# A gated delta rule's chunk inverse: 16x16 blocks inverted on VectorE by way of HBM, doubling from there on TensorE

## The chip, the core and the metric

One core of a Trainium2 chip runs the whole program: five engines (PE is TensorE, DVE is VectorE, ACT is ScalarE, POOL is GpSimd, SP is SyncE, which here only issues DMAs), each with its own instruction queue that is worked off strictly in order, and semaphores between them. SBUF and PSUM have 128 partitions. The metric is the time of one execution on the device in microseconds; the median of the runs shown is the kernel's time. Everything is float32.

## The reference, cut to what matters

Four transformer layers in two blocks. The change touches one mixer of the third layer, a gated delta rule that is run forwards and backwards over 512 tokens (context and latent) in chunks of 128, for 16 value heads on 8 key heads:

```python
gcum = cumsum(gc)                                            # per head, within a chunk of c = 128
decay = exp(where(tri, gcum[:, None] - gcum[None, :], -inf))
kk = einsum('id,jd->ij', kc, kc)
m = where(strict, bc[:, None] * kk * decay, 0.0)
sol = triangular_solve(eye + m, rhs, lower=True, unit_diagonal=True)   # the inverse of I + m
u, w = sol[:, :DN_HEAD_V], sol[:, DN_HEAD_V:]
v_new = u - w @ s
o = (qc * exp(gcum)[:, None]) @ s + (qc @ kc.T * decay) @ v_new
s = s * exp(gcum[-1]) + (kc * exp(gcum[-1] - gcum)[:, None]).T @ v_new
```

So each chunk needs a 128x128 decay matrix per head and direction, two key products, the inverse of a unit triangular 128x128 matrix, and then a recurrence over the state `s`.

## The kernel before, in words

Weights stream through a ring of four 1 MB slots in SBUF (`load`, L1079, on SP). The third layer starts with the query, key and value projection; then comes the **delta stage** (`pe_delta`, `act_delta`, `pool_delta`, `dve_delta`, `sp_delta`, loops at L1426, L1720, L1888, L1972, L1691), during which nothing is streamed and the ring's 8192 columns hold the stage's own tiles; the gate projection (L230 from `pe_z`) follows.

There are 16 **problems** x = 4i + c: group i of four value heads, chunk c of four, both directions at once (lanes d = 0 and 1). A problem's inverse is made first, without the state, and used one or two steps later. Step s runs from -2 to 15 and holds three things, interleaved by hand in each engine's queue:

- the *recurrence* of problem s: state times keys (`pe_state_keys` L1589, `dve_state_in` L2142), the keys turned (`pe_key_turn` L1602) and scaled (`act_tails` L1856), new values (`pe_new_values` L1616, `act_new_values` L1868), queries (`pe_queries` L1628; their decay rows are loaded by SP at L1700 and multiplied by `pool_queries` L1937), output (`pe_out` L1639), next state (`pe_state_next` L1647, `dve_state_next` L2168). At c = 0 there is no state yet, so no state keys and no queries; at c = 3 no next state.
- the upper *levels* 3 to 6 of the inverse of problem a = s + 1. The inverse is built by doubling: with blocks of size 2^level inverted, a level multiplies M by them from one side (`pe_left` L1560), masks the product (`dve_left` L2093), transposes the other blocks (`act_mixed` L1841, `pe_turn` L1569, `act_turned` L1847), multiplies (`pe_right` L1578) and adds the result in (`dve_right` L2101). Each level waits for the one before.
- for problem n = s + 2 everything ahead of that: the decay exponents as a product of masks on TensorE (`pool_gates` L1906, `pe_decays` L1521, two products of 512 columns), their exponential (`act_decays`), the mask (`pool_masks` L1926), the key products (`pe_keys` L1538 and L1539), M (`dve_keys` L2109 to L2118), its transpose (`pe_turn_keys` L1547, `act_turned_keys`), level 0 (`dve_first`) and levels 1 and 2.

The order of the work is what is written in the loops; every hand-over is a counting semaphore (`then_inc`, `wait_ge`). SP's part of the stage is 24 loads of 256 KB (two in each step with c above 0), each issued after the output of the step before.

Of the kernel before, what the change touches and what calls it, by code (L numbers as in the profile page):

```python
# [40 lines left out]
LEVELS = 7  # L41
# [56 lines left out]
def build_program(nc, t, out, BLOCKS=2):  # L98

    ctx = ExitStack()  # L100
    with ctx:
# [6 lines left out]
        decays = nc.dram_tensor("decays", (128, 128), F32, kind="Internal").ap()  # L108
        ring = sb("ring", RING * CHUNK)
# [964 lines left out]
        def _(sp):  # L1074
# [22 lines left out]
            if second:  # L1097
# [7 lines left out]
                sp.wait_ge(second.S2["yp1"], LEV * DELTA_STEPS // 2)  # L1105
# [114 lines left out]
CD = _offsets([("tri0", 128), ("tri1", 128), ("strict0", 128), ("strict1", 128), ("pair", LEVELS * 128)])  # L1220
# [15 lines left out]
LEV = LEVELS - 1  # L1236
# [16 lines left out]
class SecondBlock:  # L1253


    def __init__(self, b):
# [3 lines left out]
        self.kst = b["sb"]("kst", 1024)  # L1260
        self.S2 = b["sems"]("""loaded_c2 arena_free ab_psum ab_ln ab_in g_ready gc_psum gc_ready
            l_sq l_sum l_rinv l_done v_psum_t v_copied
            turned_g decays_out
            gs gm ec em kk bl mt mc di id rc0 rc1 tt0 tt1 lt0 lt1
            yp0 yp1 yr0 yr1 up0 up1 dn0 dn1
# [9 lines left out]
    def views(self):  # L1275
# [5 lines left out]
        ring, small, rows, rinv = (self.b[n] for n in ("ring", "small", "rows", "rinv"))  # L1281
        self.AT = [[ring[:, 1024 * n + 512 * d:1024 * n + 512 * d + 512] for d in range(2)] for n in range(3)]
        self.DT = [ring[:, 3072 + 1024 * n:4096 + 1024 * n] for n in range(3)]
        self.M = [ring[:, 6144 + 1024 * n:7168 + 1024 * n] for n in range(2)]
# [3 lines left out]
        self.Y = [rows[:, :], rinv[:, :]]  # L1288
        self.LT = [self.kst[:, 512 * n:512 * (n + 1)] for n in range(2)]
        self.S, self.R, self.QE, self.KTL = ([area(24576 + 1024 * n + 512 * d, 512) for d in range(2)] for n in range(4))  # L1290
        self.tail = [[small[:, 48 + 8 * n + 4 * d:52 + 8 * n + 4 * d] for d in range(2)] for n in range(3)]
        g = self.gates
        self.g_, self.beta, self.gcum, self.begn, self.t1, self.t2 = (
            g[:, 128 * n:128 * (n + 1)].rearrange("p (t h) -> p t h", t=4) for n in range(6))
        self.el = self.t1
# [4 lines left out]
    def strict(self, d):  # L1300
        return self.c2[:, CD[f"strict{d}"]:CD[f"strict{d}"] + 128]

    def pair(self, level):
        return self.c2[:, CD["pair"] + 128 * level:CD["pair"] + 128 * (level + 1)]
# [8 lines left out]

    def mixed_ones(self, tile, first):

        return bass.AP(tensor=tile.tensor, offset=tile.offset + first,
                       ap=[list(tile.ap[0]), [256, 4], [4, 64], [3 - 2 * first, 2]])

    def mixed_lanes(self, tile):

        return bass.AP(tensor=tile.tensor, offset=tile.offset + 1, ap=[list(tile.ap[0]), [256, 4], [4, 64], [1, 2]])
# [361 lines left out]
    def sp_delta(self, sp):  # L1683
# [7 lines left out]
        for s in range(DELTA_STEPS):  # L1691
            i, c = divmod(s, 4)
            if c == 0:
                continue
# [1482 lines left out]
```

## Time and profile before

| | us |
|---|---|
| runs (3), median | 3128.74 |
| lowest, highest | 3119.36, 3128.99 |
| profiled execution: span | 3124.0 |
| delta stage on TensorE, first to last of its products | 1539.8 to 1999.4 |

The profiled execution's own time outside the span isn't listed; its span is 4.7 us below the median. The page's first part gives the busy time of each engine, the timeline each instruction (or a run of equal ones) with its start in us from the span's start, its length and the idle time ahead of it with what ended it. A matmul of 128x128 in float32 stands in the records as two, so "x8" of `pe_left` are the products of four heads; a transpose stands as one. Back-to-back matmuls overlap in the records, so what one group costs TensorE is the distance from its start to the next group's start.

### The profile page before, as it was taken

What the parts mean: (1) busy time and instruction counts of PE and PEld (TensorE: products, weight loads), DVE (VectorE), ACT (ScalarE), POOL (GpSimd) and SP (SyncE); (2) the same over time, 40 slices, a digit from 0 to 9 for tenths busy, and PEclk for the clock granted to TensorE, in tenths of its full rate; (3) what the DMA queues carried; (4) which work ended last, traced back from release to release, by engine and by line L of the source; (5) the groups of instructions that cost most, each with busy time, mean ns of one, the idle gap of its engine ahead of it and who ended that gap; (6) DMA issues with size and microseconds to landing.
All of it is one profiled execution on the core that took longest, in us unless ns stands there. A gap on an engine that the chain in (4) does not pass through costs nothing.

```text
span 3124.0 us, 39229 instructions
## 1 busy us (share of the span) xinstructions
PE 2994.7 (96%) x15545; PEld 2337.4 (75%) x15545; DVE 1396.2 (45%) x2271; ACT 714.2 (23%) x1336; POOL 623.6 (20%) x497
## 2 busy tenths in 40 slices
PE   7999999999999999999889999989999999999999
PEld 3565488887666888544488988878688887698888
DVE  2245478753244332455456666575454222223100
ACT  1134121100332330333244444321100001321100
POOL 1000145443000000000122322244355441020000
PEclk9999999999999999999999999999999999999999
DMA  7446222223436444433100000222122223111443
GB/s 295 173 158 243 94 82 94 81 95 104 133 128 227 164 148 148 188 135 148 62 8 13 16 15 15 82 80 81 68 90 86 84 92 125 69 41 54 148 148 108
DMA packets 51952, 337.66 MB, mean 108 GB/s; under 512 B 6448, under 2 KB 8112, under 8 KB 12752
## 3 DMA queue, kind: packets, MB, share of 16 engines
q1 hardware_dynamic: 47088, 323.05, 28.5%
q10 hardware_dynamic: 3120, 7.14, 0.6%
q0 software_dynamic: 1584, 5.21, 0.5%
q8 instruction: 116, 1.90, 0.2%
q14 instruction: 44, 0.36, 0.0%
HBM read 334.26 MB, written 1.11 MB: 107 GB/s over the span
## 4 chain that ended last, share of the span: by engine, by line
PE 82%; issue 10%; DVE 3%; ACT 2%; DVEq 1%; DMA 1%; POOL 0%; POOLq 0%; ACTq 0%; SPq 0%
PE psum L2694 28%; PE psum L230 21%; PE psum L355 3%; PE psum L1578 3%; PE psum L264 3%; PE psum L660 3%; PE psum L1560 3%; PE psum L2250 2%; PE psum L1569 1%; PE psum L490 1%; PE psum L517 1%; ACT h_sb L1045 1%; PE psum L1616 1%; PE psum L1521 1%; PE psum L1639 1%
## 5 line engine op out<-in xcount | busy, mean ns | idle before, releaser
L230 PE MATMUL psum<-h_sb,ring 128*128 128x256 f32 (+1 forms) x2400 | 728.6, 464 | 18.7 <-ACT h_sb L1045 18.7
L230 PEld LDWEIGHTS psum<-h_sb,ring 128*128 128x128 f32 x2400 | 456.2, 192 | 278.9 <-issue 223.5
L2694 PE MATMUL psum<-arena,ring 128*128 128x256 f32 x1688 | 383.2, 379 | 0.2 <-DVE arena L2757 0.2
L2694 PEld LDWEIGHTS psum<-arena,ring 128*128 128x128 f32 x1688 | 320.6, 190 | 44.2 <-DVE arena L2757 0.6
L2694 PE MATMUL psum<-arena,c 128*128 128x256 f32 x1080 | 249.0, 379 | 0.0
L230 PE MATMUL psum<-arena,ring 128*128 128x256 f32 x992 | 220.9, 386 | 9.4 <-DVE arena L1015 4.7
L2694 PEld LDWEIGHTS psum<-arena,c 128*128 128x128 f32 x1080 | 205.1, 190 | 29.7 <-issue 1.9
L1906 POOL TENSOR_TENSOR ring<-c,gates 128x512 f32<-128x512 f32 x32 | 32.6, 1041 | 950.9 <-PE psum L264 735.0
L230 PEld LDWEIGHTS psum<-arena,ring 128*128 128x128 f32 x992 | 192.5, 194 | 37.8 <-DVE arena L1015 5.1
L2694 PE MATMUL psum<-h_sb,ring 128*128 128x256 f32 x688 | 155.7, 379 | 8.6 <-DVE kst L2773 8.6
L2709 POOL TENSOR_TENSOR rows<-ring 128x512 f32<-128x512 f32 (+1 forms) x39 | 52.9, 1356 | 553.1 <-DVE arena L2737 334.7
L2723 ACT COPY kst<-psum 128x256 f32<-128x256 f32 x55 | 20.3, 369 | 612.9 <-PE psum L2694 583.9
L2694 PEld LDWEIGHTS psum<-h_sb,ring 128*128 128x128 f32 x688 | 130.5, 190 | 28.6 <-issue 11.1
L1953 DVE SCALAR_TENSOR_TENSOR arena<-psum,vec,arena 128x508 f32<-128x508 f32 (+1 forms) x128 | 95.6, 748 | 113.6 <-ACT arena L1712 106.1
L472 DVE SCALAR_TENSOR_TENSOR x_sb<-psum,mods,x_sb 128x256 f32<-128x256 f32 x48 | 22.5, 482 | 239.5 <-PE psum L230 190.0
L355 PE MATMUL psum<-ring,h_sb 128*128 128x256 f32 x512 | 117.5, 389 | 10.4 <-ACT h_sb L1045 10.4
L264 PE MATMUL psum<-ring,silu_w 128*32 128x256 f32 x1536 | 107.9, 410 | 18.4 <-DMA ring<-in_stream 11.6
L2711 POOL TENSOR_TENSOR ring<-ring 128x512 f32<-128x512 f32 (+1 forms) x79 | 122.3, 1548 | 14.6 <-issue 4.0
L355 PEld LDWEIGHTS psum<-ring,h_sb 128*128 128x128 f32 x512 | 97.4, 193 | 31.9 <-issue 11.7
L2713 POOL TENSOR_TENSOR c<-ring 128x512 f32<-128x512 f32 (+1 forms) x79 | 113.0, 1430 | 11.2
L1560 PE MATMUL psum<-ring 128*128 128x128 f32 x768 | 105.3, 278 | 7.3 <-DVE ring L2101 6.6
L264 PEld LDWEIGHTS psum<-ring,silu_w 128*32 128x32 f32 x1536 | 43.5, 115 | 89.8 <-issue 47.4
(321 smaller groups left out, 4388.7 us busy)
## 6 DMA issues: line engine op xcount, KB each, us to landing
ring<-in_stream SPq DMA_DIRECT2D x302, 1024.0 KB, 4.8
arena<-decays SPq DMA_DIRECT2D x24, 256.0 KB, 3.6
x_sb<-in_x ACTq DMA_DIRECT2D x1, 2048.0 KB, 19.1
arena<-in_rpb POOLq DMA_DIRECT2D x32, 64.0 KB, 8.1
arena<-in_c POOLq DMA_DIRECT2D x1, 1120.0 KB, 9.7
x_sb<-in_ctx ACTq DMA_DIRECT2D x1, 1024.0 KB, 10.0
c<-in_c ACTq DMA_DIRECT2D x1, 1024.0 KB, 4.9
out<-x_sb POOLq DMA_DIRECT2D x1, 1024.0 KB, 5.0
```

Of the source, the lines that this page charges most:

```text
L230: ins = pe.matmul(out_ap, lhs(k), rhs(k), start=first and k == 0, stop=last and k == nk - 1)
L264: ins = pe.matmul(bank(7)[32 * j:32 * (j + 1), 0:256], silu[:, a // (2 * ADA_CHUNKS), k, ADA_ROWS - 2 - 2 * q:2 * ADA_ROWS - 2 - 2 * q], w ...
L355: ins = pe.matmul(bank(rho % 4)[:, tt * 256:(tt + 1) * 256], h[:, k, tok:tok + 128], w[:, slot, k, :], start=k == 0, stop=k == KT - 1)
L660: ins = pe.matmul(bank(rho % 4)[:, 0:tok], w[:, n % RING, k, rho % 2 * 128:(rho % 2 + 1) * 128], y[:, k, 0:tok], start=first and k == ks[0 ...
L1560: ins = pe.matmul(self.part(self.b["bank"](2 * p), n), self.part(self.M[p], n), self.mixed(self.DT[x % 3], level, 1, n), start=True, stop= ...
L1578: ins = pe.matmul(self.part(self.b["bank"](2 * p + 1), n), self.part(self.LT[p], n), self.part(self.Y[p], n), start=True, stop=True)
L1953: ins = dve.scalar_tensor_tensor(z[:, :, lo:hi], u[:, :, lo + shift:hi + shift], b["v"]("dn_conv", 1, 20 * j + 5 * q + 2 + shift), z[:, :, ...
L2250: ins = pe.matmul(bank(rho % 2)[:, tt * 256:(tt + 1) * 256], h[:, k, tok:tok + 128], w[:, (n0 + c) % RING, k, :], start=k == 0, stop=k == ...
L2694: ins = pe.matmul(dst, self.seven_weights(n, i, k, nk), self.seven_moving(x, sums, i, k, nk), start=first and j == 0 and k == 0, stop=last ...
L2709: pool.tensor_tensor(s3, a11, a21, ALU.subtract)
L2711: pool.tensor_tensor(a21, a21, a22, ALU.add)
L2713: pool.tensor_tensor(s2, a21, a11, ALU.subtract)
```

## The change

The inverse now starts from 16x16 blocks. VectorE inverts all of them for two problems at a time (a *batch*), one block to a partition: 2 lanes x 4 heads x 8 blocks is 64 partitions for one problem. To get there, the transposed and the plain M of each problem are written to HBM by SP, and their diagonal blocks are read back, one to a partition; the inverses go out to HBM and come back spread over the tokens, where GpSimd places them in the tile DT. TensorE then does levels 4, 5 and 6 alone.

The decay exponents are no longer products on TensorE: the cumulated gates are written to HBM once, SP loads them as rows (`sum_rows`), GpSimd adds a bar of zeros and -1e30, ScalarE takes the exponential with the own gate as its bias. Problems run four steps ahead (`LEAD` = 4, steps -4 to 15), so the tiles for decays become five and for M four; Y and LT become single. The transposes of the last four value heads move ahead of the loop. In a step the key products and `dve_keys` stand in the first half of the queues and the block inverse, in even steps from -2 to 12, in the second; `pe_queries`, `pe_out`, `act_new_values` and `dve_state_in` are split by lane. SP's queue now holds all of this in one order: per step the rows, the query rows, in even steps the inverses out and in, then the keys out and the blocks in. The lines below are the core; the lines that go are shown only where a line in the same place takes over, and the old versions of these functions stand above.

```diff
+BASE = 16
+LEVEL0 = 4
+LEV = LEVELS - LEVEL0
+LEAD = 4
+KEYS_PITCH = 128 // BASE * (BASE * 128 + BASE)
...
-        for s in range(-2, DELTA_STEPS):
-            if s == -1:
-                for hv in range(12, DN_HEADS):
-                    self.pe_turn_v(pe, hv)
+        for hv in range(12, DN_HEADS):
+            self.pe_turn_v(pe, hv)
+        for s in range(-LEAD, DELTA_STEPS):
-            a, n = self.problem(s + 1), self.problem(s + 2)
+            a, n = self.problem(s + 1), self.problem(s + LEAD)
             c = s % 4 if s >= 0 else None
-            if n is not None:
-                self.pe_decays(pe, n)
-            if a is not None:
-                self.pe_left(pe, a, 3)
             if c is not None and c > 0:
                 self.pe_state_keys(pe, s, 0)
             if a is not None:
-                self.pe_turn(pe, a, 3)
+                self.pe_left(pe, a, 4)
             if c is not None and c > 0:
                 self.pe_state_keys(pe, s, 1)
-            if a is not None:
-                self.pe_right(pe, a, 3)
...
                 self.pe_turn_keys(pe, n)
             if a is not None:
                 self.pe_turn(pe, a, 5)
+            if c is not None and c > 0:
+                self.pe_queries(pe, s, 1)
             if a is not None:
                 self.pe_right(pe, a, 5)
+            if c is not None:
+                self.pe_out(pe, s, 0)
             if a is not None:
                 self.pe_left(pe, a, 6)
+            if c is not None:
+                self.pe_out(pe, s, 1)
...
+        def keys_out(x, lane, tile):
+            dst = bass.AP(tensor=keys_d.tensor, offset=(2 * x + lane) * 4 * KEYS_PITCH,
+                          ap=[[128, 128], [KEYS_PITCH, 4], [1, 128]])
+            sp.dma_start(dst, self.heads(tile)).then_inc(T["keys_out"], 16)
+        def own_blocks(x, lane):
+            src = bass.AP(tensor=keys_d.tensor, offset=(2 * x + lane) * 4 * KEYS_PITCH,
+                          ap=[[BASE * 128 + BASE, 32], [128, BASE], [1, BASE]])
+            at = 64 * lane + 32 * (x % 2)
+            dst = self.inv[at:at + 32, :].rearrange("p (r i) -> p r i", r=BASE)
+            sp.dma_start(dst, src).then_inc(T["blocks"], 16)
...
+        sp.wait_ge(self.b["S"]["products"], 2 * self.b["sched"]["2z"][0])
+        for x in range(5):
+            sum_rows(x)
+        for s in range(-LEAD, DELTA_STEPS):
+            n = self.problem(s + LEAD)
+            if s > 0:
+                for d in range(2):
                     sp.wait_ge(T[f"op{d}"], s)
-                row = 32 * ORDER[d][c] + 16 * d + 4 * i
-                src = bass.AP(tensor=rows.tensor, offset=128 * row, ap=[[0, 128], [1, 512]])
-                sp.dma_start(self.QE[d], src).then_inc(T["qd"], 16)
+                if n is not None:
+                    sum_rows(n)
+                if s % 4 > 0:
+                    for d in range(2):
+                        sp.dma_start(self.QE[d], row_of(rows, s, d)).then_inc(T["qd"], 16)
+            m = self.batch(s)
+            if m is not None:
+                sp.wait_ge(T["inv"], m + 1)
+                for lane, tile in enumerate((self.inv, self.inv_turned)):
+                    dst = bass.AP(tensor=inv_d.tensor, offset=(128 * m + 32 * lane) * 256, ap=[[64 * 256, 2], [256, 32], [1, 256]])
+                    sp.dma_start(dst, tile[64 * lane:64 * lane + 64, :]).then_inc(T["inv_out"], 16)
+                sp.wait_ge(T["inv_out"], 32 * (m + 1))
+                for x in (2 * m, 2 * m + 1):
+                    if x > 1:
+                        sp.wait_ge(T["id"], x - 1)
+                    src = bass.AP(tensor=inv_d.tensor, offset=(128 * m + 64 * (x % 2)) * 256, ap=[[BASE, 128], [8 * 256, 8], [1, BASE]])
+                    if x % 2:
+                        sp.wait_ge(T["inv_in"], 16 * x)
+                    sp.dma_start(self.E[x % 2].rearrange("p (h i) -> p h i", h=8), src).then_inc(T["inv_in"], 16)
+            if n is not None:
+                sp.wait_ge(T["kr"], 2 * n + 2)
+                keys_out(n, 0, self.LTK)
+                sp.wait_ge(T["keys_out"], 32 * n + 16)
+                own_blocks(n, 0)
+                sp.wait_ge(T["mc"], n + 1)
+                keys_out(n, 1, self.M[n % 4])
+                sp.wait_ge(T["keys_out"], 32 * (n + 1))
+                own_blocks(n, 1)
...
+        return s // 2 + 1 if s % 2 == 0 and -2 <= s < DELTA_STEPS - 2 else None
...
+    def act_decays(self, act, x, d):
+        T = self.S2
+        i, c = divmod(x, 4)
+        act.wait_ge(T["barred"], 2 * x + d + 1)
+        for n in range(4):
+            hv = 16 * d + 4 * i + n
+            part = self.part(self.AT[x % 5][d], n)
+            ins = act.activation(part, part, ACT.Exp, bias=self.ngcum[:, ORDER[d][c], hv:hv + 1])
+        ins.then_inc(T["ec"], 1)
...
+    def pool_bars(self, pool, x):
+        T, spread = self.S2, self.b["spread"]
+        pool.wait_ge(T[f"rows{x % 5}"], 32 * (x // 5 + 1))
+            sums = self.heads(self.AT[x % 5][d])
+            pool.tensor_tensor(sums, sums, spread(self.bar(d), 4, 1), ALU.add).then_inc(T["barred"], 1)
...
+    def pool_inverse(self, pool, x):
+        T, spread = self.S2, self.b["spread"]
+        pool.wait_ge(T["inv_in"], 16 * (x + 1))
+        if x > 2:
+            for d in range(2):
+                pool.wait_ge(T[f"vn{d}"], x - 2)
+        own = spread(spread(self.own_block, 4, 1), BASE, 3)
+        dst = self.DT[x % 3].rearrange("p (h b i d) -> p h b i d", h=4, b=8, d=2)
+        src = self.E[x % 2].rearrange("p (d h i) -> p d h i", d=2, h=4)
+            ins = pool.tensor_tensor(dst[:, :, :, :, d], spread(src[:, d], 8, 2), own, ALU.mult)
+        ins.then_inc(T["id"], 1)
...
+            if c is not None and c > 0:
+                self.dve_state_in(dve, s, 0)
             if n is not None:
                 self.dve_keys(dve, n, 0)
             if a is not None:
             if n is not None:
                 self.dve_keys(dve, n, 1)
+                self.dve_left(dve, a, 5)
+            if m is not None:
+                self.dve_inverse_fours(dve, m)
+            if m is not None:
+                self.dve_inverse_eights(dve)
             if a is not None:
+            if m is not None:
+                self.dve_inverse_last(dve)
+            if c is not None and c % 2:
+                self.dve_out(dve, s)
...
+        dve.wait_ge(T["ec"], 2 * x + d + 1)
+        dve.tensor_copy(self.tail[x % 5][d], self.heads(decays)[:, :, LAST[d]])
+        if d == 0 and x > 0:
+            dve.wait_ge(T["mt"], x)
+            dve.wait_ge(T["keys_out"], 32 * x - 16)
...
+        if d == 1:
+            dve.tensor_tensor(self.LTK, self.LTK, self.tmp, ALU.add)
+        dve.tensor_tensor(at, at, self.b["spread"](kq, 2, 2), ALU.mult).then_inc(T["kr"], 1)
...
+    def dve_inverse_fours(self, dve, m):
+        T = self.S2
+        dve.wait_ge(T["blocks"], 64 * (m + 1))
+        if m > 0:
+            dve.wait_ge(T["inv_out"], 32 * m)
+        dve.tensor_tensor(self.inv, self.inv, self.c2[:, CD["upper"]:CD["upper"] + BASE * BASE], ALU.mult)
         dve.drain()
-        lanes = self.M[p].rearrange("p (n d) -> p n d", d=2)
-        dve.tensor_tensor(self.LT[p], lanes[:, :, 0], lanes[:, :, 1], ALU.add)
-        dve.tensor_tensor(dt, self.mixed_lanes(self.M[p]), self.head_pairs(self.pair(0)), ALU.mult)
-        dve.drain().then_inc(T["bl"], 1)
-        dve.tensor_tensor(dt, self.head_pairs(self.b["ident"][:, :]), dt, ALU.subtract).then_inc(T["di"], 1)
-
-    def dve_state_in(self, dve, s):
+        dve.memset(self.inv_at(0, (BASE + 1, BASE)), 1.0)
+        for at, row, col, shape in ((2, (1, (68, 4), (0, 2)), (18, (68, 4), (1, 2)), ((68, 4), (1, 2))),
+                                    (3, (2, (68, 4), (16, 2)), (35, (68, 4), (0, 2)), ((68, 4), (16, 2)))):
+            new = self.half[:, 0:8].rearrange("p (q c) -> p q c", q=4)
+            dve.tensor_tensor(new, self.inv_at(*row), self.inv_at(*col), ALU.mult)
+            dve.drain()
+            dst = self.inv_at(at, *shape)
+            dve.tensor_tensor(dst, dst, new, ALU.add)
+            dve.drain()
...
+        n, cells = len(tops), size * size
+        wide = self.tmp[:, 0:n * cells * size].rearrange("p (a k) -> p a k", k=size)
+        half = self.half[:, 0:n * cells]
+        for side in range(2):
+            for q, top in enumerate(tops):
+                corner = top + size
+                out = wide[:, q * cells:(q + 1) * cells, :].rearrange("p (a b) k -> p a b k", a=size)
+                if side == 0:
+                    rows = self.inv_at(top, (BASE, size), (0, size), (1, size))
+                    cols = self.inv_at(corner, (0, size), (1, size), (BASE, size))
+                else:
+                    rows = self.b["spread"](half[:, q * cells:(q + 1) * cells].rearrange("p (a k) -> p a k", a=size), size, 2)
+                    cols = self.inv_at(top + size * (BASE + 1), (0, size), (1, size), (BASE, size))
+                dve.tensor_tensor(out, rows, cols, ALU.mult)
+            dve.drain()
+            if side == 0:
+                dve.tensor_reduce(half, wide, AX.X, ALU.add)
+            else:
+                for q, top in enumerate(tops):
+                    out = wide[:, q * cells:(q + 1) * cells, :].rearrange("p (a b) k -> p a b k", a=size)
+                    dve.tensor_reduce(self.inv_at(top + size, (BASE, size), (1, size)), out, AX.X, ALU.add)
+            dve.drain()
+    def dve_inverse_eights(self, dve):
+        self.dve_inverse_pairs(dve, 4, (0, 8 * (BASE + 1)))
+    def dve_inverse_last(self, dve):
+        self.dve_inverse_pairs(dve, 8, (0,))
+        turned = self.inv_turned[64:128, :].rearrange("p (r c) -> p r c", r=BASE)
+        dve.tensor_copy(turned, self.inv[64:128, :].rearrange("p (c r) -> p r c", r=BASE))
+        dve.drain().then_inc(self.S2["inv"], 1)
```

## Rows read from the trace of the kernel before

**Rows 1.** The page, first part: busy time, share of the span and instructions of each engine

```profile
PE 2994.7 (96%) x15545; PEld 2337.4 (75%) x15545; DVE 1396.2 (45%) x2271; ACT 714.2 (23%) x1336; POOL 623.6 (20%) x497
```

**Rows 2.** Windows, one step of the delta stage: length, busy of each engine, clock, DMA

```profile
1617.00:1644.00 27.00, 27.00 (x228) 25.92 (x227) 18.70 (x44) 12.42 (x30) 7.91 (x9) 1.00 0.08 21
```

**Rows 3.** Timeline, TensorE late in step 1, and where step 3 begins: start, length, work

```profile
1640.84 1.08 PE L1560 MATMUL psum<-ring 128*128 128x128 f32 x8
1641.76 0.60 PE L1569 MATMUL psum<-ident,kst 128*128 128x128 f32 x4
1642.19 1.06 PE L1647 MATMUL psum<-arena 128*128 128x128 f32 x8
1643.12 1.13 PE L1578 MATMUL psum<-rinv,kst 128*128 128x128 f32 x8
1644.09 1.88 PE L1521 MATMUL psum<-ring,c 128*128 128x512 f32 x4
1645.81 1.07 PE L1560 MATMUL psum<-ring 128*128 128x128 f32 x8
...
1671.37 1.88 PE L1521 MATMUL psum<-ring,c 128*128 128x512 f32 x4
```

**Rows 4.** Timeline before step 0: one level of the inverse with nothing beside it

```profile
1560.30 1.18 PE L1560 MATMUL psum<-ring 128*128 128x128 f32 x8 [0.78 <-DVE ring L2101]
1561.32 0.60 PE L1569 MATMUL psum<-ident,kst 128*128 128x128 f32 x4
1562.68 1.13 PE L1578 MATMUL psum<-rows,kst 128*128 128x128 f32 x8 [0.77 <-ACT kst L1847]
1563.85 0.69 DVE L2101 TENSOR_TENSOR ring<-ring,psum 128x512 f32<-128x512 f32 x1 [1.64 <-PE psum L1578]
```

**Rows 5.** Timeline, VectorE: a small chain before step 0, and two kinds of step 2

```profile
1564.78 0.17 DVE L1065 TENSOR_SCALAR amul<-mods 128x16 f32<-128x16 f32 x1
1565.03 0.18 DVE L1067 TENSOR_TENSOR amul<-amul,vec 128x16 f32<-128x16 f32 x1
...
1651.04 1.13 DVE L2113 SCALAR_TENSOR_TENSOR ring<-psum,gates,ring 128x128 f32<-128x128 f32 x4
...
1652.24 0.69 DVE L2118 TENSOR_TENSOR ring<-ring,psum 128x512 f32<-128x512 f32 x1
```

**Rows 6.** Timeline, GpSimd and ScalarE in steps 1 and 2

```profile
1639.76 2.81 POOL L1937 TENSOR_TENSOR arena<-arena 128x256 f32<-128x256 f32 x4
...
1646.77 2.51 POOL L1926 TENSOR_TENSOR ring<-rows,c 128x512 f32<-128x512 f32 x2 [3.61 <-ACT rows L1825]
...
1654.65 2.18 ACT L1868 ACTIVATE arena<-psum,gates 128x128 f32<-128x128 f32 x8 [0.36 <-PE psum L1616]
```

**Rows 7.** DMAs: L1700 (SP's issue in ns, landing in us), and the write of `decays`

```profile
L1700 SPq DMA_DIRECT2D arena<-decays x24: 319/320/434, 1545.4 to 1985.1; - x24
...
DMA to landing us min/median/max: 3.0/3.6/5.5
...
decays<-gates SPq DMA_DIRECT2D x1, 64.0 KB, 6.2
```

**Rows 8.** L1124 from 776 us: 16 DMAs of 64 KB in 256-byte pieces, issued together

```profile
DMA to landing us min/median/max: 2.2/7.1/10.1
```

**Rows 9.** TensorE after 7.67 us of idleness, and its granted clock just then (windows)

```profile
1552.90 1.11 PE L1547 MATMUL psum<-ident,kst 128*128 128x128 f32 x4 [7.67 <-DVEq L2131]
...
1553.00:1555.00 2.00, 1.32 (x5) 0.92 (x6) 0.63 (x1) 0.94 (x2) 0.00 (x0) 0.50 0.00 0
```

**Rows 10.** Timeline: the stage's first row loads, steps 14 and 15, the gate projection

```profile
1545.40 0.80 SPq L1700 DMA_DIRECT2D arena<-decays  x2
...
1970.52 1.17 PE L1560 MATMUL psum<-ring 128*128 128x128 f32 x8 [0.81 <-DVE ring L2101]
...
1991.02 1.06 PE L1589 MATMUL psum<-arena 128*128 128x128 f32 x8
...
1999.40 13.90 PE L230 MATMUL psum<-h_sb,ring 128*128 128x512 f32 x32
```

More of the change, by code:

```diff
@@ L1104, in _ @@
                 load(None, z0)
-                sp.wait_ge(second.S2["yp1"], LEV * DELTA_STEPS // 2)
+                for d in range(2):
+                    sp.wait_ge(second.S2[f"vn{d}"], DELTA_STEPS)
                 load(None, z0 + 1)
@@ L1235 @@
 SEVEN2_SUMS = OUT0_SUMS + 8
-LEV = LEVELS - 1
 def plan_second(plan):
@@ L1561, in pe_left @@
                             self.mixed(self.DT[x % 3], level, 1, n), start=True, stop=True)
-        ins.then_inc(T[f"yp{p}"], 1)
+        ins.then_inc(T["yp"], 1)
     def pe_turn(self, pe, x, level):
-        T, p, e = self.S2, x % 2, x // 2
-        pe.wait_ge(T[f"rc{p}"], LEV * e + level)
+        T = self.S2
+        pe.wait_ge(T["rc"], LEV * x + level - LEVEL0 + 1)
         for n in range(4):
-            ins = pe.transpose(self.part(self.b["bank"](2 * p + 1), n), self.part(self.LT[p], n), self.b["ident"][:, :])
@@ L1570, in pe_turn @@
-        ins.then_inc(T[f"tt{p}"], 1)
+            ins = pe.transpose(self.part(self.b["bank"](1), n), self.part(self.LT, n), self.b["ident"][:, :])
+        ins.then_inc(T["tt"], 1)
     def pe_right(self, pe, x, level):
-        T, p, e = self.S2, x % 2, x // 2
-        pe.wait_ge(T[f"yr{p}"], LEV * e + level)
-        pe.wait_ge(T[f"lt{p}"], LEV * e + level)
+        T = self.S2
+        pe.wait_ge(T["yr"], LEV * x + level - LEVEL0 + 1)
+        pe.wait_ge(T["lt"], LEV * x + level - LEVEL0 + 1)
@@ L1881, in pool_delta @@
     def pool_delta(self, pool):
-        T = self.S2
-        z0 = self.b["sched"]["2z"][0]
-        pool.wait_ge(T["l_done"], 1)
-        pool.wait_ge(self.b["S"]["products"], 2 * (z0 - 2))
-        self.pool_gates(pool, 0)
-        pool.wait_ge(self.b["S"]["products"], 2 * z0)
-        for s in range(-2, DELTA_STEPS):
-            n, m, q = self.problem(s + 2), self.problem(s + 3), self.problem(s + 1)
+        for s in range(-LEAD, DELTA_STEPS):
+            n, m = self.problem(s + LEAD), self.problem(s + 2)
@@ L2111, in dve_keys @@
         for n in range(4):
             hv = 16 * d + 4 * i + n
-            dve.scalar_tensor_tensor(self.lane(self.M[p], d, n), self.part(src, n // 2),
-                                     self.beta[:, ORDER[d][c], hv:hv + 1], self.part(decays, n), ALU.mult, ALU.mult)
+            dve.scalar_tensor_tensor(self.part(self.LTK if d == 0 else self.tmp, n), self.part(src, n // 2),
+                                     self.nbeta[:, ORDER[d][c], hv:hv + 1], self.part(decays, n), ALU.mult, ALU.mult)
```

382 lines of the change are left out of this document (159 added, 223 removed).

## The prediction, made blind

> **What bounds the kernel now.** I read the page's first part, then the stage of the change by windows, then one step of it by the timeline. TensorE is busy 96% of the span [rows 1]; in the delta stage a window as long as a step has 27.00 us of its 27.00 us busy, beside 18.70 of VectorE, 12.42 of ScalarE and 7.91 of GpSimd [rows 2]. So TensorE's queue sets a step. From start to start [rows 3]: the decay products L1521 cost 1.72 us (1644.09 to 1645.81), a level's left product 0.92, its transpose 0.43, its right product 0.97, and the whole step, from 1644.09 to 1671.37, 27.28 us. A level with nothing beside it takes 1560.30 to 1564.54, 4.24 us, of which TensorE works 2.3: the rest are hand-overs to ScalarE and VectorE [rows 4].
>
> **What goes.** Per step the decay products and three levels of six: 1.72 + 3 x 2.32 = 8.7 us of TensorE, so a full step's queue would be 18.6 us. Were TensorE still the bound, four steps would cost 4 x 18.6 less what c = 0 and c = 3 lack (5.4) = 69 us, and 16 steps 276.
>
> **What comes, VectorE.** Four scaled products cost 1.13 us and a 512-column pass 0.69 [rows 5]; a small operation with its drain I take at 0.25 (0.17 to 0.18 busy there, plus the drain). `dve_keys` of both lanes: 2 x (0.2 + 1.13 + 0.69) + 0.69 for the new addition = 4.7. A batch's inverse: fours 0.45 for 256 columns, 0.15 and four small ones, 1.6; eights some seven small ones, 1.75; the last four passes of 512 columns with drains and a turned copy of 256, 3.5. Together 6.9 in every second step, an estimate between 4.5 (the same columns without drains) and 9. Beside it stand per step six mask or add passes (4.1), state in and state next (2.3 each), and the output in odd steps (1.4): some 20 us in an even step, 15 in an odd one. That alone would be no new bound. ScalarE gains eight exponentials (2.2, as L1868 [rows 6]) and loses six copies and one wide exponential: nothing. GpSimd: bars 2.5, placing 2.5, queries 2.8 [rows 6] against some 20 us: nothing by itself.
>
> **What comes, SP's queue.** This is the step that decides. SP works in order, and a `wait_ge` holds back every DMA behind it. Before, it only loaded query rows in this stage. Now, from the moment VectorE signals a batch's inverse (**I**), SP must, one after the other: write the inverses (2 issues) and wait for the landing; read problem 2m and wait; read 2m + 1; write the keys of n and wait; read blocks; write the second lane and wait; read blocks; and only then issue the rows of problem n + 1. Those rows go through GpSimd's bar and ScalarE's exponential to `dve_keys` of the next, odd step, where VectorE and (with `act_turned` behind `act_decays`) ScalarE and TensorE stand in line behind them. The decays ready is the **gate G**. After G, VectorE still has to make that problem's keys, finish the odd step, and reach the next inverse in the even step's second half, whose blocks come from keys made behind G. So I to G to the next I is a closed round over two steps, and its length is the period.
>
> *I to G.* An issue is 0.32; a load of 256 KB lands in 3.0 to 5.5, median 3.6; the write of `decays` took 6.2, behind weight loads [rows 7]; 64 KB in 256-byte pieces land in 2.2 when first in line, 7.1 in the middle, 10.1 behind others [rows 8]. No row shows 64-byte pieces (1024 to a read of the inverses) or a write in a quiet queue. I take 3.6 for every landing, as the quiet load of the same stage is nearest, 4.5 for the read in 64-byte pieces (between 2.2 and 7.1), and 1.0 to 1.5 for pieces queued ahead. Inverses out 0.64 + 3.6 = 4.2; in 0.32 + 4.5 = 4.8; second read issued, keys out 0.64 + 3.6 + 1.5 = 5.7; blocks, keys out 0.64 + 3.6 + 1.0 = 5.2; blocks, rows 0.96 + 3.6 + 1.0 = 5.6; bar 1.25, exponentials 1.1: **28 us**. Ends: all landings at their shortest (2.2 and 3.0) 19; at 6.2, 7.1 and 5.5 for the rows, 37.
>
> *G to I.* VectorE's own work there: keys twice 9.4, ten level passes 6.9, state next 2.3, output 1.4, state in 2.3, inverse 6.9 = 29. It doesn't run through: levels 5 and 6 of the odd step leave it waiting some 6 us (each level is 4.24, of which it works 1.4, and little else is left to fill it), and the even step's rows, issued behind the odd step's keys, come some 2.5 us after VectorE could take them. **37.5 us**, ends 29 and 40.5.
>
> Period 65.5 us for two steps, 32.8 a step where it was 27.3, and no engine is near full in it. One rule of the Trainium skill speaks for less: "DMA: Bandwidth & Descriptors", section "Anatomy of one DMA", puts a DMA at about 2.0 us and its bytes at 436 GB/s, which by my estimate makes 64 KB 2.2 and 256 KB 2.6. The five landings would then sum to 12 us where I have 22.4 with what queues, and the period to 55. By it the kernel would end about where it does now, the edge of the second rival below. The trace's quiet loads of 256 KB take 3.0 at least and 3.6 in the middle [rows 7], not 2.6.
>
> **The sum.** The profiled run's time, 3124.0, is 4.7 below the median. Before step 0: rows are issued at 1545.4 [rows 10] and land by 1549.6, bars, exponentials and keys end 1556.9; the four key writes of problems 0 and 1 follow each other (4.0 + 3 x 5.2) to 1576.6, their blocks land 1581.5, the first inverse ends 1588.4. The inverse's way out and in and the keys of problem 2 (20.3), then those of 3 and their blocks (15.3) lead to 1624, and the inverse of step 0, with two levels in between, ends near 1636. Six rounds from there to the inverse of step 12, the last 6 us shorter, because no keys are left to make: 1636 + 393 - 6 = 2023. Then the query rows of step 13 come behind the inverses (15.1), queries on GpSimd 1.4, the rest of step 13 some 10, step 14 as before less a level (1991.02 - 1970.52 - 4.24 = 16.3), step 15 as before 8.4 [rows 10]: 51. The gate projection would start at 2074 where it started at 1999.4 [rows 10]: +75 us, so **3124 + 75 + 4.7 = 3204**. The next load z0 still waits on new values of problem 14 and lands ahead; z0 + 1 now waits for problem 15's, at most 1 us late: nothing. The last heads' transposes (0.43 each) run while the first rows load: nothing.
>
> **The rivals.**
> - *TensorE stays the bound.* 16 steps at 276, from 1619, less 4 without keys: 1891, 108 us early, 3020. It needs a round of 37 us; the lowest sum of the rows is 19 + 29 = 48. It stays only if SP's order doesn't hold as I read it, that is, if the change doesn't do what its loops say. Chance 0.05.
> - *Short landings* (the other side). All landings 2.2 and 3.0 and half of VectorE's waits filled: round 19 + 33 = 52, start 18 us earlier and end 7 earlier, so 1618 + 312 - 6 + 44 = 1968: -31, 3098. The price of a landing decides: each 1 us on all five moves 6 rounds by 30 us, and break-even is a round near 56. For it: the stage leaves the DMA queues nearly empty [rows 2]. Against: the pieces are 4 to 32 times smaller than those of rows 7. Chance 0.17, about 0.1 of it below -0.3%.
> - *Cold TensorE.* After 7.67 us of idleness four transposes took 1.11 us against 0.60, with a granted clock of 0.50, the 1.2 GHz level [rows 9 and 3]. Every round has such idleness ahead of G; new values and levels 4 and 5 behind it at half speed add some 3 us to a round: 6 x 3 = 18, 3222. "TensorE: Matmul & The Clock Gate" in the Trainium skill, section "What's actually happening", says the same, that the array is throttled by default and activity lifts it; the row agrees. Chance 0.17.
> - *Long landings.* Round 40.5 + 37 = 77, end 10 later: +160 or so, 3288. For it: rows 8 under load. Chance 0.08.
>
> **Chances and range.** The forecast's own range, rounds of 60 to 72 us, is 3165 to 3245, with the remaining 0.53. Left out below 3090 are TensorE's rival and half of the short end, above 3285 half of the long one. A difference of 0.3% (9 us) is about what a measurement of this kernel can tell from none: faster 0.15, same 0.06, slower 0.79.
>
> **What would show it.** In the changed kernel's timeline: gaps on TensorE once in two steps at `pe_right` of level 4, ended by ScalarE, behind bars on GpSimd that wait for a DMA; starts of `dve_inverse_last` 60 to 70 us apart; SP's issues strung out behind landings. It would be wrong if keys and rows landed within 2 to 3 us, or if step lengths alternated little. A busy share of TensorE near 60% in the stage would speak for the round, one near 95% for the first rival.

## The result, and the profile after

The changed kernel takes 3167.1 us, median of four runs (3158.9 to 3185.3), against 3124.1 for the kernel before on the same chip (four runs, 3118.5 to 3129.0): a ratio of 1.0141 [1.0105, 1.0178], **43 us slower**. The forecast was 3204, with 3165 to 3245 as its own range and 3090 to 3285 as the outer one. The profiled execution has a span of 3156.7, 10.4 below the kernel's median. In it the gate projection starts at 2030.8, where it started at 1999.4 before [rows 10], so 31.4 of its 32.7 us lie in the delta stage.

The page, first part and the slices of TensorE's busy share and granted clock (against [rows 1]):

```profile
PE 2898.4 (92%) x14521; PEld 2259.9 (72%) x14521; DVE 1363.9 (43%) x2289; ACT 684.1 (22%) x1352; POOL 612.8 (19%) x481
...
PE   7999999998999999999667667899999999999999
...
PEclk8999999999999999999778878999999999999999
```

TensorE has 96 us less to do and the program is longer. Its busy share falls in slices 20 to 26, around the delta stage, and the granted clock in slices 20 to 25. Windows over three rounds of that stage, each from one signal of a batch inverse to the next (two steps; columns as in [rows 2]):

```profile
1627.70:1686.80 59.10, 43.55 (x328) 42.27 (x328) 32.44 (x84) 22.24 (x64) 14.57 (x16) 0.86 0.26 61
1686.80:1745.20 58.40, 38.95 (x280) 37.52 (x280) 28.94 (x74) 22.20 (x64) 11.79 (x12) 0.82 0.21 53
1745.20:1804.00 58.80, 42.40 (x328) 41.09 (x328) 32.73 (x84) 22.21 (x64) 14.57 (x16) 0.85 0.25 61
```

Where one step had 27.00 of 27.00 us of TensorE busy [rows 2], two steps now have 39 to 44 of 59, VectorE has 29 to 33, and the 16 transfer engines are used at a quarter. Over a whole round no engine is full. That leaves an order in which each waits for the next, and the timeline shows it. SP's issues of the round from 1686.76 (start, length of the issue):

```profile
1686.76 0.51 SPq L1706 DMA_DIRECT2D inv_d<-blk  x1
1687.31 0.48 SPq L1706 DMA_DIRECT2D inv_d<-vec  x1
1691.99 0.37 SPq L1714 DMA_DIRECT2D c<-inv_d  x1
1694.24 0.38 SPq L1714 DMA_DIRECT2D gates<-inv_d  x1
1694.67 0.57 SPq L1674 DMA_DIRECT2D keys_d<-kst  x1
1697.18 0.33 SPq L1681 DMA_DIRECT2D blk<-keys_d  x1
1697.55 0.49 SPq L1674 DMA_DIRECT2D keys_d<-c  x1
1700.54 0.32 SPq L1681 DMA_DIRECT2D blk<-keys_d  x1
1700.97 0.91 SPq L1669 DMA_DIRECT2D ring<-gsums  x2
...
1745.22 0.49 SPq L1706 DMA_DIRECT2D inv_d<-blk  x1
```

VectorE has signalled when SP's first write is issued, at 1686.76 (**I** of the prediction). SP stands still four times before it issues the rows of the odd step's problem at 1700.97. GpSimd, ScalarE and TensorE of the same round:

```profile
1694.25 2.06 POOL L1937 TENSOR_TENSOR ring<-c,small 128x512 f32<-128x512 f32 x2 [20.63 <-DMA c<-inv_d]
1705.83 2.48 POOL L1924 TENSOR_TENSOR ring<-ring,c 128x512 f32<-128x512 f32 x2 [9.52 <-DMA ring<-gsums]
...
1707.13 1.28 ACT L1850 ACTIVATE ring<-ring,gates 128x128 f32<-128x128 f32 x4 [10.14 <-POOL ring L1924]
...
1696.45 2.04 PE L1533 MATMUL psum<-ring,silu_w 128*128 128x128 f32 x8 [7.31 <-POOL ring L1937]
...
1709.02 2.05 PE L1551 MATMUL psum<-rows,kst 128*128 128x128 f32 x8 [6.15 <-ACT kst L1875]
```

TensorE waits twice in the odd step: 7.31 us for the inverse that comes back through memory, then 6.15 us at the right product of level 4. That one is behind ScalarE's copy L1875, which stands behind the exponentials L1850, which waited 10.14 us for bars, which waited 9.52 us for the rows. The first exponentials end at 1708.41 (**G**), 21.65 us behind I; the next I is 36.8 us behind G. The two halves of the round are unlike. Windows from I to G and from G to the next I:

```profile
1686.76:1708.41 21.65, 7.57 (x48) 7.22 (x48) 5.61 (x18) 1.93 (x6) 4.64 (x5) 0.73 0.35 89
1708.41:1745.22 36.81, 31.38 (x232) 30.31 (x232) 23.33 (x56) 20.27 (x59) 7.15 (x8) 0.88 0.12 31
```

From I to G TensorE has 7.6 of 21.65 us busy; from G to the next I it has 31.4 of 36.8, and 35.7 of 37.6 in the round before. The mean of the round hides that TensorE is near full in its second half.

### The profile page after: what moved, and what is told of

Its sections match the earlier page's. It is cut to its first block, busy times and chain, and to the rows that moved or that the text cites. A ratio compares the mean times of both kernels' runs of the same rounds, so it can differ in the third digit from the quotient of the medians.

```text
span 3156.7 us, 37412 instructions
## 1 busy us (share of the span) xinstructions
PE 2898.4 (92%) x14521; PEld 2259.9 (72%) x14521; DVE 1363.9 (43%) x2289; ACT 684.1 (22%) x1352; POOL 612.8 (19%) x481
## 4 chain that ended last, share of the span: by engine, by line
PE 73%; issue 11%; DVE 5%; DMA 5%; ACT 3%; DVEq 1%; POOL 1%; SPq 0%; POOLq 0%; ACTq 0%
PE psum L2752 28%; PE psum L233 21%; PE psum L358 3%; PE psum L267 3%; PE psum L663 3%; PE psum L2308 2%; PE psum L493 1%; PE psum L1551 1%; DMA inv_d<-vec 1%; PE psum L520 1%; DMA ring<-in_stream 1%; DMA ring<-gsums 1%; ACT h_sb L1048 1%; PE psum L2409 1%; PE psum L505 1%
## 5 line engine op out<-in xcount | busy, mean ns | idle before, releaser
L1924 POOL TENSOR_TENSOR ring<-ring,c 128x512 f32<-128x512 f32 x32 | 39.9, 1269 | 886.4 <-DMA ring<-gsums 886.4
L1551 PE MATMUL psum<-rows,kst 128*128 128x128 f32 x384 | 60.9, 308 | 50.5 <-ACT kst L1875 50.0
```

Of the source, the lines that this page charges most:

```text
L1551: ins = pe.matmul(self.part(self.b["bank"](1), n), self.part(self.LT, n), self.part(self.Y, n), start=True, stop=True)
L1924: pool.tensor_tensor(sums, sums, spread(self.bar(d), 4, 1), ALU.add).then_inc(T["barred"], 1)
```

## The experiments

All are edits of the changed kernel and are compared, like it, with runs of the kernel before on their own chip. The theory is the prediction's: a round closed through SP's order, I to G to the next I, sets the stage. The rivals: VectorE's added work sets it; the transfers as such do; TensorE's lower clock does. Six rounds are measured in each profiled execution from the second signal of an inverse to the eighth. They show what an edit does more closely than the medians: those come from different chips, and a profiled execution can start the stage a dozen us later than another (SP's first row loads are issued between 1537.7 and 1550.2), whatever the edit. The edits are shown shortened, in part in words.

| kernel | median us | ratio to before | six rounds, us | against the changed kernel |
|---|---|---|---|---|
| changed kernel | 3167.1 | 1.0141 [1.0105, 1.0178] | 349.3 | |
| A, rows ahead | 3121.2 | 0.9973 [0.9953, 0.9994] | 301.4 | -47.9 |
| D, inverses written twice | 3206.5 | 1.0242 [1.0194, 1.0291] | 379.7 | +30.4 |
| E, inverse cut | 3133.3 | 1.0008 [0.9988, 1.0029] | 326.2 | -23.1 |
| W, TensorE kept busy | 3169.6 | 1.0134 [1.0106, 1.0161] | 344.8 | -4.5 |
| C, halves exchanged, rows ahead | 3092.9 | 0.9899 [0.9854, 0.9943] | 280.8 | -68.5 |
| C0, halves exchanged alone | 3125.6 | 0.9993 [0.9979, 1.0007] | 316.2 | -33.1 |
| C2, C with rows in the write's shadow | 3083.9 | 0.9872 [0.9847, 0.9896] | 278.6 | -70.7 |
| C3, C2 with rows behind the first read | 3069.5 | 0.9816 [0.9789, 0.9843] | 260.0 | -89.3 |

### A: the odd step's rows ahead of the inverse

```diff
-    if s > 0: wait op >= s; sum_rows(n); query rows of s
+    if s > 0 and s % 2 == 0: step_rows(s)       # the same three, for s
+    if s >= 0 and s % 2 == 0: step_rows(s + 1)  # and for the odd step
     m = self.batch(s)
     if m is not None: wait inv; ...
```

> One edit to the changed kernel: in an even step SP issues the odd step's rows (sums of the decays, and the query rows) before it waits for the batch inverse, instead of behind the inverses' trip and both key trips. Nothing is computed differently. Theory (a round closed through SP's order: inverse signalled, trips, rows, bars, exponentials, VectorE, next inverse): the rows are on the chip before the inverse is signalled, so the gate of the odd step's keys falls from 21.7 us behind the signal to what GpSimd then sets, its own part of the inverse (9.7 us behind the signal in the changed kernel's trace) and behind it bars 1.25 and exponentials 1.28: 12.3 us. Round 59 to about 50, over six rounds some -50 us: 3115 (3095 to 3135). Rivals: VectorE's added work or TensorE at its lower clock sets the stage, and SP's order is only where the waiting shows: 3167, no change within 10.

Measured: 3121.2, 46 us less than the changed kernel; rounds of 50.2 us in the mean. Timeline of one round, SP, GpSimd and ScalarE:

```profile
1686.63 0.80 SPq L1669 DMA_DIRECT2D ring<-gsums  x2
...
1690.94 0.52 SPq L1711 DMA_DIRECT2D inv_d<-blk  x1
...
1698.46 2.06 POOL L1942 TENSOR_TENSOR ring<-c,small 128x512 f32<-128x512 f32 x2 [20.67 <-DMA c<-inv_d]
1700.48 2.50 POOL L1929 TENSOR_TENSOR ring<-ring,c 128x512 f32<-128x512 f32 x2
...
1701.79 1.28 ACT L1855 ACTIVATE ring<-ring,gates 128x128 f32<-128x128 f32 x4 [0.57 <-POOL ring L1929]
```

The rows are issued 4.3 us before the signal instead of 14.2 behind it, the bars follow GpSimd's part of the inverse with no gap, and G is 12.1 us behind I (1690.94 to 1703.07). Only the order of issues was changed: no work, no transfer, no byte. That by itself takes away the whole loss against the kernel before (ratio 0.9973). The rivals expected no change.

### D: the inverses written twice

```diff
+    sp.wait_ge(T["inv_out"], 64 * m + 32)
+    (both writes again)
-    sp.wait_ge(T["inv_out"], 32 * (m + 1))
+    sp.wait_ge(T["inv_out"], 64 * (m + 1))
```

> The changed kernel with the two inverses written to memory a second time, behind a wait for the first, in each of the seven batches: some 5.2 us (issue 0.5 and landing 4.66 by its trace) more on SP's string and on nothing else. Theory: each of the six rounds is longer by all of it, about 5 us, and the prologue's batch by a part: +31 to +37, 3200 (3190 to 3210). Rival (the trips lie beside other work, VectorE or TensorE sets the stage): 3167, no change within 10.

Measured: 3206.5, 39 us more. SP's timeline of one round:

```profile
1707.11 0.52 SPq L1706 DMA_DIRECT2D inv_d<-blk  x1
...
1712.29 0.49 SPq L1710 DMA_DIRECT2D inv_d<-blk  x1
...
1717.42 0.37 SPq L1718 DMA_DIRECT2D c<-inv_d  x1
```

The second write takes 5.13 us; the mean round grew from 58.2 to 63.3, by 5.07. This wait on SP's string has no slack: all of it reaches the round, while TensorE, VectorE and the transfer engines all had room beside it in that half of the round.

### E: a shorter inverse on VectorE

```diff
 def dve_inverse_eights(self, dve):
-    self.dve_inverse_pairs(dve, 4, (0, 8 * (BASE + 1)))
 def dve_inverse_last(self, dve):
-    self.dve_inverse_pairs(dve, 8, (0,))
     (copy and signal stay)
```

> The changed kernel without the two later parts of the batch inverse (the step from 4x4 to 8x8 blocks and the one from 8x8 to 16x16 are left out; the copy, the signal and their places stay). It takes 2.4 and 3.4 us, 5.8 us, from VectorE in each of seven batches. Theory: the step to 8x8 lies where VectorE waits for TensorE's level 5 anyway or not, the last one lies right ahead of the signal and on the round: -3.4 to -5.8 a round, -20 to -40 in all, 3137 (3125 to 3147), and the stage still shows rounds of 53 to 56 us with the odd step's keys waiting for rows. Rival that VectorE's inverse is the whole price of the change: below 3124, and the waiting for rows is gone. Rival that the transfers alone set the stage: 3167.

Measured: 3133.3, 34 us less, and 3.85 us less in a round. The groups of the last part in the changed kernel, by form (count, busy in all, mean ns):

```profile
L2172 DVE TENSOR_TENSOR rinv<-blk 128x512 f32<-128x512 f32 x14 | 14.4, 1032 | 0.5
...
L2175 DVE TENSOR_REDUCE blk<-rinv 128x64 f32<-128x512 f32 x7 | 4.8, 686 | 0.5
L2179 DVE TENSOR_REDUCE blk<-rinv 128x64 f32<-128x512 f32 x7 | 4.8, 686 | 0.5
```

Those are (14.4 + 4.8 + 4.8) / 7 = 3.43 us a batch. In all VectorE has 4.7 and 4.9 us less to do in two rounds of like steps, not the 5.8 expected, as the step to 8x8 is 1.5 us a batch and not 2.4. Of that, 3.85 us reach the round. The last part stands right ahead of the signal, so it is likely that it counts nearly whole and the step to 8x8 little; both were left out at once, so the split is not shown. With the two parts gone the rounds are still 54.4 us, and in the round that was read TensorE still waits 6.25 us at the right product of level 4: the inverse is one term of the round, not the bound.

### W: TensorE kept busy in the gaps

```diff
+    if a is not None and s % 2 and s > 0: 24 products of the identity into bank 0
     self.pe_left(pe, a, 4)
...
+    if a is not None and s % 2 and s > 0: wait yr of level 4; 20 of them
     self.pe_right(pe, a, 4)
```

> The changed kernel with matrix products of the identity, whose results nobody reads, in the two gaps that TensorE has in each odd step: 24 ahead of the wait for the inverse at level 4 (gap 7.3 us) and 20 ahead of the wait for the turned blocks at its right product (gap 6.2 us). Nothing else changes. In the changed kernel's trace the granted clock of a round is 0.82 to 0.86, and after the gaps the left product took 2.04 us instead of 1.07, the right one 2.05 instead of 1.07, the new values 3.34 instead of 2.05. Theory (the round through SP's order sets the stage): of these only the last two lie behind the gate of the round, so at most 2.3 us a round come back, and as much may be lost where a filler runs over the end of a gap: 3167 to 3150. Rival that TensorE's lower clock is what makes the stage long: its 39 to 43 us of work in a round shrink by a seventh, 5 to 7 us a round, 35 in all: 3130.

Measured: 3169.6, no change that can be told from none. Windows over two of its rounds:

```profile
1639.20:1698.60 59.40, 51.94 (x416) 50.59 (x416) 33.10 (x84) 22.12 (x64) 14.58 (x16) 0.94 0.25 61
1698.60:1755.90 57.30, 46.74 (x368) 45.13 (x368) 29.14 (x74) 21.97 (x64) 11.80 (x12) 0.94 0.23 54
```

The granted clock is 0.94 where it was 0.86 and 0.82, and the rounds are 57.5 in the mean instead of 58.2. So the low clock follows the waits and does not make them: the rival asked for 5 to 7 us a round. What comes back is about what the right product behind the second gap gained (1.13 us instead of 2.05 in the round that was read). The test leaves a part open: the filler ended 3.1 us too early there, and the new values behind it still took 3.2 to 3.5 us in five of the six rounds, where they take 2.05 at the full clock.

### C, C0: the halves exchanged

In the even steps VectorE inverts in the first half and makes the next keys in the second; what turns those keys on TensorE and ScalarE goes behind level 6. C also issues the odd step's rows ahead of the even step's keys, C0 does not.

```diff
 # dve_delta
-    keys 0, right 4, keys 1, left 5, fours, right 5, eights, left 6, last
+    m: fours, right 4, eights, left 5, last, right 5, keys 0, left 6, keys 1
 # sp_delta, C alone, behind the inverses' loads
+    if s >= 0 and s % 2 == 0: step_rows(s + 1)
     if n is not None: wait kr; keys_out(n, 0, ...)
```

> The changed kernel with its two halves exchanged in the steps that invert a batch: there VectorE inverts in the first half of the step and takes the next problem's key products in the second; TensorE's and ScalarE's turning of those keys moves behind level 6; SP sends the inverses before it sends these keys, and then the odd step's rows. All work is the same. Theory: the inverse is signalled about 15 us earlier against the step that needs it, its trip of 9.7 us ends before that step begins, and no wait for it or for rows closes a round any more; what is left is TensorE's own work, 39 to 43 us in two steps by the changed kernel's trace: round 59 to some 42 (39 to 50), over six rounds -100: 3065 (3040 to 3115), faster than the kernel before. Rivals, by which the added work itself costs the time (VectorE's inverse, the transfers, TensorE's lower clock): 3167, no change within 15.

> The run before this with the exchanged halves, but with SP's order left as in the changed kernel: the odd step's rows go behind the two trips of the even step's keys. Theory (SP's order of rows sets what is left): with the halves exchanged those keys' trips now end later in the step; by that run's trace two of them are 2.3 to 2.5 us each with their issues, so the rows are issued some 6 us later than there, at 1724.6 instead of 1718.6 in the step that was read, the odd step waits so much longer in each of six rounds, and 36 of its 74 us are lost again: 3130 (3115 to 3160). Rival (the exchange of halves alone brings it, the rows' place is nothing): 3093, no change against the exchanged halves with rows ahead.

Measured: C 3092.9, C0 3125.6. C is faster than the kernel before, by 1.0% (0.6 to 1.5), though not by as much as forecast: rounds of 46.8, not 42. C0 came out 4 us below its forecast: the 6 us by which the rows wait for the keys' trips cost (316.2 - 280.8) / 6 = 5.9 us in each round. A moves the rows (further ahead than C does), C0 exchanges the halves; alone they are worth 46 and 42 us, C with both 74. One round of C, SP and TensorE, shows what was left:

```profile
1710.68 0.50 SPq L1711 DMA_DIRECT2D inv_d<-blk  x1
...
1715.87 0.38 SPq L1719 DMA_DIRECT2D c<-inv_d  x1
...
1718.59 1.01 SPq L1671 DMA_DIRECT2D ring<-gsums  x2
...
1720.34 1.15 PE L1535 MATMUL psum<-ring,c 128*128 128x128 f32 x8 [1.48 <-POOL ring L1946]
...
1727.43 1.53 PE L1553 MATMUL psum<-rows,kst 128*128 128x128 f32 x8 [2.39 <-ACT kst L1884]
```

The inverse still needs 9.7 us from the signal to level 4, as in the changed kernel, but that time now lies beside the even step's second half: in this round TensorE waits 1.48 us for it, not 7.31. The waiting for the rows shrank from 6.15 to 2.39.

### C2, C3: where the rows go

C2 issues the odd step's rows while the inverses' write is under way and puts the even steps' exponentials behind the turned level 5. C3 moves the rows once more, between the two reads of the inverses.

```diff
     (both writes of the inverses)
+    step_rows(s + 1)               # C2
     wait inv_out; read of problem 2m
+    step_rows(s + 1)               # C3 instead
     wait inv_in; read of problem 2m + 1
```

> The exchanged halves, improved after their trace: the odd step's rows are issued while the inverses' write is under way (before: behind it and behind the second load of the inverses), and in the even steps ScalarE's exponentials, which its keys need only in the second half now, go behind the turned level 5. By that trace TensorE idles 2.3 us ahead of the right product of level 4 in the even step and 2.4 in the odd one, both behind ScalarE's exponentials that wait for rows. Theory: both gaps go, and with them the 2.2 us by which the odd step's left product of level 4 and keys are spread: round 46 to 42, some -25 over six rounds: 3068 (3050 to 3085). Rival (VectorE's and TensorE's own chain of levels is next, and as long): 3093.

Measured: 3083.9, 9 us less than C instead of 25; the intervals of the two ratios overlap, and their six rounds differ by 2.2 us, so these runs cannot tell C2 from C. The first read of the inverses in C2 (KB, median us to landing):

```profile
c<-inv_d SPq DMA_DIRECT2D x6, 64.0 KB, 5.1
```

And TensorE's wait for it in one odd step:

```profile
1724.19 1.97 PE L1535 MATMUL psum<-ring,c 128*128 128x128 f32 x8 [4.45 <-POOL ring L1952]
```

The read lands in 5.1 us (C: 2.3), because 1 MB of rows was put in front of it, and level 4 waits 4.45 us for it (C: 1.48). What the rows gained, the inverse lost. I had counted the issue as free and not what it puts into the queues.

> As the run before, but the odd step's rows are issued between the two loads of the inverses instead of during their write. In the run before the first load landed 5.1 us behind its issue (2.3 in the run with the rows behind both loads), so the block-diagonal start of the step came 3 us later and GpSimd's bars, which stand behind it in its order, came no sooner. Theory (the load queues behind the 1 MB of rows on the same transfer engines): with the load ahead of the rows it lands in 2.2 to 2.3 us again, the odd step's left product starts 3 us earlier and the bars follow at once, so the gain that was forecast there comes now in part: -2 to -3 us in each of six rounds against the run before, 3068 (3060 to 3078). Rival (the chain of levels is next and as long): 3084, no change.

Measured: 3069.5, with a forecast of 3068. The two reads of the inverses (KB, median us to landing):

```profile
c<-inv_d SPq DMA_DIRECT2D x7, 64.0 KB, 2.2
gates<-inv_d SPq DMA_DIRECT2D x7, 64.0 KB, 5.4
```

TensorE's two waits in one odd step, from the timeline:

```profile
1725.50 1.15 PE L1535 MATMUL psum<-ring,c 128*128 128x128 f32 x8 [0.67 <-POOL ring L1952]
1730.55 1.13 PE L1553 MATMUL psum<-rows,kst 128*128 128x128 f32 x8 [0.35 <-ACT kst L1890]
```

And a window of 43 us around that step, nearly a round:

```profile
1709.00:1752.00 43.00, 37.39 (x303) 36.16 (x303) 32.89 (x82) 21.67 (x62) 13.12 (x14) 0.96 0.35 84
```

Now the second read, which nobody needs before the next step, has the late place. Both gaps are under 0.7 us in this step (in the others up to 1.7 and 1.5), TensorE is busy in 37.4 of 43.0 us at a granted clock of 0.96, and the kernel is **1.8% faster than the kernel before** [1.6 to 2.1%]: it computes the same as the change does, in another order.

## Why the prediction held, and where its sizes were off

**The mechanism held.** The forecast said that SP's in-order queue closes a round over two steps, that gaps open on TensorE at the right product of level 4 once in two steps behind exponentials and bars that wait for rows, and that no engine is near full. The round, the gaps and their chain are there as described, though the last holds for the mean of a round only; A and D show that the order of SP's issues and waits sets the length, and C that the change's other half, the inverse's place late in the step, does so too. TensorE as the bound of the whole (the first rival) did not come; 67 to 74% busy was seen where about 60% was named as the sign of the round. One of the signs named for being wrong came by half: the keys did land within 2 to 3 us, the rows did not.

**The time is inside the narrower range by luck.** That range stood for rounds of 60 to 72 us, and the rounds are 58.2. The measured 3167 is above 3165 because the profiled execution lies 10.4 us below the median, where the forecast added 4.7.

**The period was 58.2 us, not 65.5.** Six rounds took 349.3 us where 387 were forecast. Of the two halves of the round shown, G to I was 36.8 for 37.5, and I to G 21.65 for 28. I to G by term, forecast and then measured from the issues shown: inverses out 4.2, 5.2; first read 4.8, 2.25; second read issued and keys out 5.7, 2.9; blocks and second keys out 5.2, 3.4; blocks and rows 5.6, 5.3; bars and exponentials 2.4, 2.6. **The mis-sized step is the price of a landing in small pieces**, and with it what was added for pieces that queue ahead. Medians in the stage (KB each, us to landing):

```profile
ring<-gsums SPq DMA_DIRECT2D x32, 256.0 KB, 4.5
...
keys_d<-kst SPq DMA_DIRECT2D x16, 256.0 KB, 2.4
...
blk<-keys_d SPq DMA_DIRECT2D x32, 32.0 KB, 1.9
...
c<-inv_d SPq DMA_DIRECT2D x8, 64.0 KB, 2.3
gates<-inv_d SPq DMA_DIRECT2D x8, 64.0 KB, 2.2
```

So the reads of inverses and blocks and the write of keys were at or below the short ends I had named (2.2 and 3.0) [rows 7 and 8], or 0.1 above, while the rows and the inverses' write (4.7) were longer than my 3.6. The short-landing rival had the right pieces and went too far with the rest: its round was 52.

By the Trainium skill, "DMA: Bandwidth & Descriptors", section "Anatomy of one DMA", the five landings would be 12 us, by the prediction's estimate; from issue to release they sum to 17.3 here (4.7, 2.25, 2.5, 3.0, and 4.9 until the bars start), and my 22.4 was as far above. By that estimate its price fits the pieces (2.2 for 64 KB, 2.3 measured; 2.6 for 256 KB of keys, 2.4) and not the rows (4.5), nor the two writes of inverses (4.7). That section's fit is for DMAs that GpSimd issues, which the prediction left out; these are issued by SP. Of the rows four loads, 1 MB, are mostly issued at once, but that is not all of their price: where only two were issued, they still landed in 3.8 and 3.9 us.

**VectorE's inverse.** Forecast 6.9 us a batch; the groups of lines L2145 to L2190 sum to 45.3 us in seven batches, 6.5 busy, and some 7.3 with the drains between (1.4, 1.7 and 4.2 in the round shown). This term was right.

**The ends.** The second signal was forecast for 1636 and came at 1627.7; from the last one to the gate projection it was 53.8 for 51. With -8, -38 and +3 the forecast of 2074 becomes 2031. The profiled execution lies 10.4 below its median, where I added 4.7. The first signal, forecast for 1588.4, came at 1575.2 here and at 1588.4 and 1588.6 in A and D: SP's first row loads are issued at 1537.7 here and at 1550.1 and 1550.2 there, so the difference comes from ahead of the stage. Its reason is open.

**G to I came right by two errors that cancel.** The forecast had 29 us of VectorE's own work in it and 8.5 us of waits. In the first five rounds VectorE is busy for 27.3 to 27.9 us (23.3 where the odd step has c = 3 and the even one c = 0, so that next state and state in are missing) and idle for 9.2 to 10.0 (13.5 and 13.7). Most of these waits are for TensorE's products (of the levels and of the next state), in the rounds of the second kind also for the even step's exponentials (2.6 us in the round shown, near the 2.5 forecast). TensorE, which this half of the sum left out, is busy for 31.4 to 35.7 of these 37 us. That the sum fits within 1 us is luck.

**The cold TensorE.** It came, and it costs less than forecast: the right product takes 2.05 us behind G for 1.13 at the full clock, the new values 3.34 for 2.05, together 2.2 us in the round shown, where 3 were named. W gave back the first of the two and little of the second, and its six rounds are 4.5 us shorter; its median shows no gain beyond its uncertainty of 9 us.

## What to carry to other kernels

Where a change moves work from a full engine to transfers, follow the queue that issues them: write down every wait in it and what stands behind, look whether the chain comes back to its start, and take that round, not the busiest engine, as the bound. Then see which engine is near full in each part of it, as the mean over the round can hide one. Ask of each link whether it must stand there: here the same work in another order went from 1.4% slower to 1.8% faster. An issue placed in the shadow of a wait is free on the queue but not in the transfers: put what is needed first ahead of the bytes that can wait.

## What the runs showed of the hardware that I had not expected

- 64 KB in 1024 pieces of 64 bytes came in 2.2 to 2.3 us with nothing ahead, and 256 KB written to memory in pieces of 512 bytes in 2.3 to 2.4. The number of pieces hardly showed; what stood in front did: the same 64 KB took 5.1 (C2) and 5.4 us (C3, second read) behind 1 MB of rows.
- Two writes of 64 KB, the inverses, took 4.7 us from the last issue to SP's next step, twice as long as the 256 KB of keys. Windows over the two writes, and over a write of keys:

```profile
1687.80:1691.00 3.20, 1.16 (x8) 0.97 (x8) 2.81 (x10) 0.00 (x0) 0.00 (x0) 0.82 0.13 33
1694.70:1697.20 2.50, 0.74 (x3) 0.78 (x4) 0.00 (x0) 0.65 (x1) 1.61 (x2) 0.50 0.62 131
```

  The mean busy share of the 16 transfer engines is 0.13 in the first, as much as two of the sixteen would give (0.125), and 0.62 in the second. In memory the pattern of the inverses' write has 2 as its outermost count, that of the keys 128. No run changed that pattern, so it is not shown whether this link of the round could be shorter by it.
- Fillers on TensorE lifted the granted clock of two rounds of the stage from 0.86 and 0.82 to 0.94 and changed the kernel's time by nothing that could be measured.
